# Third unit unsplit, second pair of scatters two steps later, gathering in two halves in the small expert passes

## The edit

It concerns the small passes above all. (1) `UNSPLIT` starts with unit 2 in place of unit 3; then the cycle is as before. With it the first three *split* units of a small pass are 0, 1 and 3, and all places that counted the first three units of a pass now count split units (`split_units`, `split_here`); at the end of the program one unit more is fetched ahead (`begun`). (2) The scatters of groups 2 and 3 stand behind pair 3 instead of pair 2, with their adds on VectorE, and the turning of the gates behind pair 5 instead of pair 4. (3) The gather's two halves stand behind pairs 11 and 12 (`GATHER_AT`) instead of both behind pair 13. ScalarE's copies of the gathered tokens, which stayed where they were, now wait for unit 27 to be spent. (4) TensorE's waits ahead of the second matrix are shorter by two for the kept rows, and the hidden columns are waited for from pair 10 on one by one.

```diff
@@ -33,9 +33,10 @@
 BIG_PASSES = (1, 2)
+GATHER_AT = (11, 12)
 AGAIN = 5
 PASSES = EXPERTS + AGAIN
-UNSPLIT = [q for q in range(2 * PAIRS) if q % 4 == 3] + [33, 38]
+UNSPLIT = [2] + list(range(7, 2 * PAIRS, 4)) + [33, 38]
 SPLIT = [q for q in range(MOE_UNITS) if q not in UNSPLIT]
@@ -420,13 +421,21 @@
+        def split_units(wide):
+
+            return list(range(MOE_UNITS)) if wide else SPLIT
+
         def high_turn(q, wide):
-            return q if wide else SPLIT.index(q)
+            return split_units(wide).index(q)
+
+        def split_here(q, wide):
+
+            return q in split_units(wide)[AHEAD:]
...
-            return q - AHEAD if wide else SPLIT[SPLIT.index(q) - AHEAD]
+            return split_units(wide)[high_turn(q, wide) - AHEAD]
@@ -480,7 +489,7 @@
-        BOUNDARY = [("y kept", 0), ("y kept", 1), ("gathered low", 0), ("gathered low", 1), ("gathered", 1)] + \
+        BOUNDARY = [("y kept", 0), ("y kept", 1), ("gathered low", 0), ("gathered low", 1)] + \
             [(name, q) for name in ("next high", "next low") for q in range(AHEAD - (name == "next low"))]
@@ -562,15 +571,16 @@
             first = first_unit(EXPERTS)
-            for q in range(AHEAD):
+            begun = SPLIT[AHEAD - 1] + 1
+            for q in range(begun):
                 load(first, EXPERTS, q)
...
                     first = first_unit(j + EXPERTS)
-                    for q in range(AHEAD, MOE_UNITS):
+                    for q in range(begun, MOE_UNITS):
                         load(first, j + EXPERTS, q)
                     first = first_unit(j + (EXPERTS + 1))
-                    for q in range(AHEAD):
+                    for q in range(begun):
                         load(first, j + (EXPERTS + 1), q)
@@ -1495,15 +1505,14 @@
                     high = moe_high(high_turn(q, wide))
+                    pe.wait_ge(*(here("high", q) if split_here(q, wide) else before("next high", high_turn(q, wide))))
                     if not wide:
-                        pe.wait_ge(*(here("high", q) if q >= AHEAD else before("next high", q)))
                         for o, left, cols, first, _ in factors:
...
                         return ins.then_inc(*tick(moe_used, kind, "spent", q))
-                    pe.wait_ge(*(here("high", q) if q >= AHEAD else before("next high", q)))
                     for o, left, cols, first, _ in factors:
@@ -1547,7 +1556,8 @@
                                 None if not wide and q in UNSPLIT else
-                                here("low", q) if q >= AHEAD - 1 else before("next low", q))
+                                here("low", q) if high_turn(q, wide) >= AHEAD - 1 else
+                                before("next low", high_turn(q, wide)))
                         if not wide and b == 0 and p >= 2:
@@ -1555,10 +1565,10 @@
                             scatter_last(g)
-                    if p == 2:
+                    if p == 3:
                         for g in range(2, 4):
                             scatter_last(g)
-                    if p == 4:
+                    if p == 5:
                         pe.wait_ge(*here("gates picked"))
@@ -1566,16 +1576,16 @@
                         ins.then_inc(*tick(e_products, kind, "gates turned"))
-                pe.wait_ge(*here("tokens picked"))
-                for b in range(2):
-                    pe.wait_ge(*(here("added", 3) if b else here("gates kept")))
-                    gather_tokens(b, slots_next).then_inc(*tick(e_products, kind, "gathered", b))
+                    if p in GATHER_AT:
+                        b = GATHER_AT.index(p)
+                        if b == 0:
+                            pe.wait_ge(*here("tokens picked"))
+                            pe.wait_ge(*here("gates kept"))
+                        gather_tokens(b, slots_next).then_inc(*tick(e_products, kind, "gathered", b))
                 for q in range(PAIRS):
                     if q == 0:
-                        pe.wait_ge(*before("y kept", 0))
-                        pe.wait_ge(*before("y kept", 1))
-                        pe.wait_ge(*here("hidden low", PAIRS - 3))
-                    if q >= PAIRS - 2:
+                        pe.wait_ge(*here("hidden low", PAIRS - 5))
+                    if q >= PAIRS - 4:
                         pe.wait_ge(*here("hidden low", q))
@@ -1754,8 +1764,8 @@
-                act.wait_ge(moe_loaded[q], 16)
-                f(moe_high(q), moe_slot(q)[0], ACT.Copy).then_inc(*tick(scalars, "first high", q))
+                act.wait_ge(moe_loaded[SPLIT[q]], 16)
+                f(moe_high(q), moe_slot(SPLIT[q])[0], ACT.Copy).then_inc(*tick(scalars, "first high", q))
             for l in range(DEPTH):
@@ -2120,7 +2130,7 @@
-                    if not wide and q in UNSPLIT:
+                    if not split_here(q, wide):
                         book.leave_out(e_scalars)
@@ -2129,9 +2139,10 @@
-                    act.wait_ge(moe_loaded[q], (i + 1) * (16 * MOE_UNITS // MOE_RING) + 16)
-                    act.wait_ge(*here("spent", MOE_UNITS - AHEAD + q if wide else SPLIT[len(SPLIT) - AHEAD + q]))
-                    f(moe_high(q), moe_slot(q)[0], ACT.Copy).then_inc(*tick(e_scalars, kind, "next high", q))
+                    u = split_units(wide_next)[q]
+                    act.wait_ge(moe_loaded[u], (i + 1) * (16 * MOE_UNITS // MOE_RING) + 16)
+                    act.wait_ge(*here("spent", split_units(wide)[q - AHEAD]))
+                    f(moe_high(q), moe_slot(u)[0], ACT.Copy).then_inc(*tick(e_scalars, kind, "next high", q))
@@ -2171,12 +2182,13 @@
                         keep_hidden(p - 1)
-                    if p == 4:
+                    if p == 5:
                         act.wait_ge(*here("gates turned"))
...
                     slots_next = SLOTS if wide_next else SMALL
+                    act.wait_ge(*here("spent", 2 * PAIRS - 1))
                     keep(xh[:, 4 * b:4 * b + 4, 0:slots_next],
@@ -3024,7 +3036,6 @@
-                dve.wait_ge(*in_pass(i - 1, "gathered", 1))
                 for t in range(2):
@@ -3084,7 +3095,8 @@
                     vx.memset(ghid[SMALL:SLOTS, :, :], 0.0)
-                rest(AHEAD - 1).then_inc(*tick(e_vectors, kind, "low", AHEAD - 1))
+                head = split_units(wide)[AHEAD - 1]
+                rest(head, AHEAD - 1).then_inc(*tick(e_vectors, kind, "low", head))
                 for p in range(PAIRS):
@@ -3098,9 +3110,9 @@
                         hidden_low(p - 1)
-                    if p in (1, 2):
-                        add_last(2 * p - 2)
-                        add_last(2 * p - 1)
+                    if p in (1, 3):
+                        add_last(p - 1)
+                        add_last(p)
                     if p == 2:
@@ -3121,7 +3133,7 @@
                     dve.wait_ge(*here("next high", q))
-                    rest(q).then_inc(*tick(e_vectors, kind, "next low", q))
+                    rest(split_units(wide_next)[q], q).then_inc(*tick(e_vectors, kind, "next low", q))
                 for n in range(2):
...
                     half_of = slice(n * 512, (n + 1) * 512)
```

## The program it belongs to

```python
D_MODEL = 1024; SEQ = 256; DEPTH = 2
N_EXPERTS = 8; TOP_K = 2; D_FF_EXPERT = 3584
...
def moe_swiglu(h, w_router, w1, w3, w2):
    logits = (h @ w_router).astype(jnp.float32)
    top_logit, top_idx = lax.top_k(logits, TOP_K)
    gates = jax.nn.softmax(top_logit, axis=-1)
    ...
    def expert_block(args):
        xblk, e = args
        return (jax.nn.silu(xblk @ w1[e]) * (xblk @ w3[e])) @ w2[e]
    yb = lax.map(expert_block, (xb, block_e)).reshape(n_rows, d)
    return jnp.zeros_like(h).at[tok].add(yb * gate[:, None])
```

## Where the time went without the edit

| | |
|---|---|
| median of 3 runs | 2701.27 us (2697.67 to 2701.36) |
| profiled execution, its own time | 2699.6 us |
| its span in the trace | 2697.8 us |
| mean granted clock of TensorE | 0.988 of full speed |
| instructions | 47127 |
| read from memory | 572.49 MB, 213 GB/s over the span |

### Profiler output for the unedited kernel

How to read it: one execution, slowest core, us unless ns; L and a number is a source line. 1 busy time by engine, 2 the same in 40 slices (tenths; PEclk the granted TensorE clock), 3 DMA queues, 4 the chain that set the end, 5 groups by cost and what they waited for, 6 DMA issues and landing times.

```text
span 2697.8 us, 47127 instructions
## 1 busy us (share of the span) xinstructions
PE 2603.4 (97%) x18358; PEld 2052.8 (76%) x18358; DVE 1822.9 (68%) x2625; ACT 1437.6 (53%) x2065; POOL 0.2 (0%) x4
## 2 busy tenths in 40 slices
PE   8999999999999999999999999999999999999998
PEld 6787777888788888867877897678886666666666
DVE  4876574435422233368666658998989898898887
ACT  6534375223422223255344645777777677777775
POOL 0000000000000000000000000000000000000000
PEclk9999999999999999999999999999999999999998
DMA  7010273324222233210114456999999999999996
GB/s 288 2 50 32 97 268 122 103 101 164 79 94 94 102 107 119 94 47 2 50 63 168 147 186 231 369 405 353 361 356 389 402 402 406 410 400 398 410 402 268
DMA packets 80005, 576.16 MB, mean 214 GB/s; under 512 B 8784, under 2 KB 10192, under 8 KB 10192
## 3 DMA queue, kind: packets, MB, share of 16 engines
q1 hardware_dynamic: 79536, 571.84, 54.5%
q10 hardware_dynamic: 288, 1.74, 0.2%
HBM read 572.49 MB, written 1.05 MB: 213 GB/s over the span
## 4 chain that ended last, share of the span: by engine, by line
PE 78%; DVE 11%; ACT 6%; issue 4%; DMA 1%; DVEq 0%; ACTq 0%; SPq 0%
PE bank L584 74%; DVE weights_low L2785 2%; DVE more_weights_low L2785 2%; PE bank L845 2%; ACT more_weights_high L1630 2%; ACT weights_high L1630 2%; DMA ring<-wstream 1%; ACT arena L1630 1%; PE bank L1266 1%; PE bank L1523 1%; DVE weights_low L2388 1%; DVE arena L2700 1%; PE bank L696 0%; DVE y_rows_low L3128 0%; PE bank L1051 0%
## 5 line engine op out<-in xcount | busy, mean ns | idle before, releaser
L1630 ACT ACTIVATE arena<-bank 128x512 f32<-128x512 f32 (+3 forms) x578 | 275.6, 492 | 765.9 <-PE bank L584 691.9
L1630 ACT ACTIVATE weights_high<-ring 128x1024 fp32r<-128x1024 f32 (+1 forms) x345 | 467.9, 1364 | 253.5 <-PE bank L584 243.1
L2388 DVE TENSOR_TENSOR weights_low<-ring,weights_high 128x1024 fp32r<-128x1024 f32 x220 | 266.8, 1224 | 399.3 <-ACT weights_high L1630 399.3
L584 PE MATMUL bank<-h_low,weights_high 128*128 128x512 f32 (+1 forms) x960 | 346.9, 361 | 0.0
L2785 DVE TENSOR_TENSOR weights_low<-ring,weights_high 128x2048 fp32r<-128x2048 f32 x125 | 285.1, 2287 | 36.9 <-ACT weights_high L1630 36.3
L584 PE MATMUL bank<-arena 64*64 64x64 f32 (+5 forms) x4944 | 267.0, 242 | 15.6 <-DVE arena L2603 4.5
L584 PEld LDWEIGHTS bank<-arena 64*64 64x64 f32 (+3 forms) x4944 | 224.5, 143 | 39.1 <-issue 14.0
L2785 DVE TENSOR_TENSOR more_weights_low<-arena,weights_high 128x2048 fp32r<-128x2048 f32 x87 | 199.1, 2288 | 20.4 <-ACT weights_high L1630 19.1
L584 PEld LDWEIGHTS bank<-h_low,weights_high 128*128 128x128 f32 x960 | 181.7, 189 | 27.5
L584 PE MATMUL bank<-weights_high,tokens_high 128*128 128x512 f32 x544 | 184.7, 427 | 1.0 <-DVEq L2941 1.0
L1630 ACT ACTIVATE weights_high<-arena 128x2048 fp32r<-128x2048 f32 x87 | 166.3, 1911 | 29.4 <-DMA arena<-wstream 17.2
(11 more groups left out here) (342 smaller groups left out, 5119.3 us busy)
## 6 DMA issues: line engine op xcount, KB each, us to landing
ring<-wstream SPq DMA_DIRECT2D x368, 1024.0 KB, 5.7
arena<-wstream SPq DMA_DIRECT2D x171, 1024.0 KB, 7.5
xT<-xin SPq DMA_DIRECT2D x2, 1024.0 KB, 6.2
cn<-consts SPq DMA_DIRECT2D x1, 1576.0 KB, 22.0
sm<-small SPq DMA_DIRECT2D x1, 1568.0 KB, 24.6
sm<-small ACTq DMA_DIRECT2D x1, 1568.0 KB, 11.4
out<-hT SPq DMA_DIRECT2D x2, 512.0 KB, 3.0
cn<-consts ACTq DMA_DIRECT2D x1, 130.0 KB, 2.7
```

What stands on the lines that cost most here:

```text
L584: return nc.tensor.matmul(o, lhsT, rhs, start=first, stop=last)
L1630: return nc.scalar.activation(o, i, func, **kw)
L2388: step(vx.tensor_tensor(ring_low[:, u % RING, cols], ring[:, u % RING, cols], wh[:, j % 4, :].bitcast(F32), ALU.subtract), "weights low", j)
```

## Measured

Run time stayed within half a per cent, up by 0.17%.

The changed kernel takes 2706.45 us, the median of 22 runs (2702.72 to 2710.7), beside 2702.1 for the kernel before (22 runs, 2696.22 to 2705.51). The ratio is 1.0017, interval 1.001 to 1.0023: slower by 4.4 us. The forecast was 2705, as a near exchange of gains and losses. The profiled execution has a span of 2702.0 us, 4.2 more than that of before.

What follows compares the result with a forecast made beforehand. TensorE, busy for 97% of the span, was taken as the bound. Passes 4 to 8 gain 1.0 us, pass 3 loses 1.3, pass 0 3.4: together 3.7 slower, 2703.3 on the profiled execution, forecast 2705, range 2695 to 2713.

Steps and rivals of the forecast that it cites:

- a near exchange of gains and losses: Whole kernel: forecast case of an exchange ending between 4 us faster and 5.4 slower; chance 0.47.
- The pass start: Start of small passes: gain of 3.9 us in passes 4 to 8, 2.4 in pass 3, 0.3 in pass 0.
- the two parts of this term: Small-pass start: unit 2 unsplit and later second scatters save TensorE 5.6 us; VectorE can give back at most 4.1.
- The gather: Units 23 to 27 get 3.1 us longer; a wait of some 3.1 us opens at the turn behind unit 28.
- 0.7 back: Small passes: 0.3 us back at the gather's old place, some 0.4 at the low half of unit 32.
- the one named: Turn behind unit 28: VectorE's small product was to release TensorE's wait of some 3 us.
- The clock: Behind the new wait at the turn, TensorE's slow clock costs 1.3 us a small pass, bounds 0 and 1.7.
- The transfers: Small passes: transfers have 5 us of room in a pass and do not set its length yet.
- The rival in which they hide everything: Small passes: the transfers are the bound and nothing changes, 2701 us; chance 0.06.
- One more unit is fetched at the end of the program: nothing: Program end: the extra fetch, behind the last unit used and beside VectorE and ACT work, costs nothing.
- the sign that was named: Steady small passes were to stay within 1 us of 108.8 if the forecast was right.

Runs made afterwards that it cites:

- The short fetch: Kernel before the change, but in passes 4 to 8 only a sixteenth of unit 3 is fetched; 2702.31 us, ratio 1.0004.

## Review

### Why the prediction was right

It was right in direction and size, and most of its terms stand.

- **The pass start.** Forecast 5 x 3.9 + 2.4 + 0.3 = 22.2 us over the small passes. In the two profiles TensorE's way from unit 0 to unit 15 is 20.6 us shorter in passes 4 to 8 together, 3.3 in pass 3 and 0.1 in pass 0: 23.9. The gather's move alone, beside the whole change, gives 22 + 1.2 = 23, with some 4 of them from the clock at the turn. VectorE sets the limit there, as forecast: it has no gap from unit 3 to unit 14. TensorE waits for it at the units that were named, 5, 6 and 10, for 1.2 us in pass 5 where 1.5 were forecast. The forecast added the two parts of this term as if each had a share of its own. They have not, as the run with the scatters at their old place shows; their sum was right because it was bounded by VectorE's work.
- **The gather.** Forecast 3.1 us for its new place, a wait of 3.1 at the turn, 0.7 back. The stretch from unit 23 to unit 27 grew by 13.01 - 9.75 = 3.26 us, the wait is 3.23 (3.08 in pass 0), its releaser the one named. Of the 0.7, pass 6 got 0.5 back: 0.2 before the turn and 0.3 behind it. With the clock the term was 7 x (3.1 - 0.7 + 1.3) = 26 us; put back, the gather gives 27.6.
- **The clock.** Forecast 1.3 a pass, between 0 and 1.7. Measured 1.4 on average; but it is no fixed price. The clock fell in five of seven passes, once for twice the time. This makes nearly all of the 1.7 us between passes 5 and 6. That the average came out is luck in part. The forecast reasoned from the length of a wait: 1.91 us had not lowered the clock, 2.68 had. The other profiles show that the length does not decide. With only the gather moved, a wait of 2.67 us at the start of pass 6 left the clock at 1.00; with the second scatters at their old place, one of 1.93 us in pass 0 lowered it (the stretch of each wait, then the stretch behind it; columns as in the earlier trace rows):

```profile
2367.70:2370.30 2.60, 0.00 (x0) 0.00 (x0) 2.59 (x3) 1.51 (x1) 0.00 (x0) 1.00 1.00 416
2370.40:2374.00 3.60, 3.60 (x11) 1.98 (x12) 3.60 (x4) 2.52 (x3) 0.00 (x0) 1.00 1.01 419
...
1674.44:1676.30 1.86, 0.01 (x1) 0.00 (x0) 1.86 (x4) 1.82 (x2) 0.00 (x0) 1.00 1.01 410
1676.40:1679.70 3.30, 3.30 (x12) 3.01 (x13) 3.04 (x10) 1.17 (x3) 0.00 (x0) 0.50 1.02 427
```

- **The transfers.** The forecast gave them 5 us of room. The short fetch shows that they had room, and with the gather put back a pass of the same transfers takes 104.8 us, 4 less than before. The rival in which they hide everything is out. The Trainium skill, "Perfetto Trace Analysis", section "Roofline", says that a core that has the memory to itself can pull more than its share of 358 GB/s, up to some 435; the 415 to 420 GB/s of the kernel with the gather put back agree, and the lower limit did not hold here.
- **What was off.** "One more unit is fetched at the end of the program: nothing" is the step that failed: it costs 1.2 us, since ScalarE copies that unit ahead of the final squares; the run with unit 3 unsplit has the old end again. Pass 0 lost 4.5 us, not 3.4: its start gained 0.1 instead of 0.3, the gather's new place took 3.3 instead of 3.1, and behind the turn it lost 1.6 where the forecast counted 0.9 (1.3 for the clock, less 0.4 that was to come back). Pass 3 lost 0.3, not 1.3, because its clock stayed up and its start gained 3.3 instead of 2.4. Passes 4 to 8 gained 0.1 together, not 1.0; passes 4 and 6, 110.2 and 107.4 us long, lie more than 1 us from 108.8, against the sign that was named. The sum by profiles, without the start that no change caused, is 4.2 + 1.5 = 5.7 us slower where 3.7 were forecast. The medians, 4.4 apart, lie between. Summed over the seven small passes, the pass starts gave 23.9 us (forecast 22.2), the gather's new place took 22.8 (21.7), 1.5 came back before the turn (2.1), and 7.1 were lost behind it (6.3). These terms are off by 0.6 to 1.7 us each and partly cancel, so a total that is right to 2 us is in part luck.

Left open: why the clock fell behind the same 3.2 us wait in passes 0, 4, 5, 7 and 8 and not in 3 and 6. Nor does it always fall at the same moment: in pass 5 it is still 1.00 for 1.3 us behind the wait, in pass 4 it is already 0.50 in the wait's last 1.3 us (columns as in the earlier trace rows):

```profile
2209.70:2210.90 1.20, 0.00 (x0) 0.00 (x0) 1.20 (x3) 1.20 (x1) 0.00 (x0) 0.50 0.95 362
...
2320.95:2322.20 1.25, 1.25 (x7) 1.07 (x8) 1.25 (x4) 0.43 (x2) 0.00 (x0) 1.00 0.97 393
```

No run here was made to tell these apart.

### What to carry to other kernels

Work that fills the time until another engine's chain ends is free only there: before it is moved, ask what it covers. Here 3.5 us of gather, with 1.9 of unit 28, covered a chain of 5.1 us; moved forward, the gather cost 3.3 us where it went and a wait of 3.2 where it had stood, with a slower clock behind the wait in five passes of seven. Two waits of TensorE on one late engine are one wait with two places: what the one gives up the other takes, until the late engine itself has less to do before both. And a loop's prefetch for a turn that never comes can lie in front of the program's last steps.

### What was not expected of the hardware

The same wait of 3.23 us lowered TensorE's clock in four passes and left it in two (3.08 us lowered it in pass 0). A wait of 2.54 us for the added rows, with the scatters at their old place, lowered it in three passes of five, and one of 1.93 us in pass 0 did too, while waits of 2.64 to 2.68 us in other profiles left it at 1.00. Some 24 us of additional products in the place of idle time made the kernel 7.6 us faster. While TensorE crept behind the wait of pass 5, the transfers ran at 124 GB/s, since no slot of the ring came free: SyncE's waits around it, 12.3 us between 2315 and 2328, are all for TensorE. None of TensorE's waits in that profile's passes is for a transfer.
